# Hybrid encoder layer on one core: the Hyena filter's preparation moved under the projection, the v rows kept in DRAM meanwhile

**Profiler page.** The page is one execution under the profiler, slowest core; times in us unless marked ns, Lnnn a source line. Parts: engine busy times, 40 slices in busy tenths (PEclk is TensorE's granted clock), DMA queues, the critical chain, the costliest instruction groups (busy, mean ns, idle before and its releaser), DMA issues.

```text
span 1556.2 us, 18618 instructions
## 1 busy us (share of the span) xinstructions
PE 1472.1 (95%) x6900; PEld 1227.5 (79%) x6900; DVE 1183.0 (76%) x998; ACT 816.8 (52%) x760; POOL 164.4 (11%) x121
## 2 busy tenths in 40 slices
PE   7999999999999998998399999999999999999994
PEld 6788888887768886877288888888888888888884
DVE  5688888964376765333688888988888888888887
ACT  5322323113431322233177777777777777777775
POOL 1000001000011400001101100111101111011110
PEclk9999999999999999998599999999999999999997
DMA  7111223232352135645899999999999999999995
GB/s 226 55 41 39 70 55 106 84 109 75 95 183 75 47 108 176 231 155 205 298 347 362 375 384 375 376 377 375 380 378 376 376 375 371 385 376 376 375 364 221
DMA packets 220169, 379.58 MB, mean 244 GB/s; under 512 B 8507, under 2 KB 87419, under 8 KB 220124
## 3 DMA queue, kind: packets, MB, share of 16 engines
q1 hardware_dynamic: 212892, 352.74, 64.0%
q0 software_dynamic: 7232, 26.22, 5.6%
HBM read 344.32 MB, written 34.60 MB: 243 GB/s over the span
## 4 chain that ended last, share of the span: by engine, by line
PE 49%; DVE 1%; DMA 0%; ACT 0%; issue 0%; POOLq 0%; POOL 0%
PE ps L1610 16%; PE ps L1612 15%; PE ps L1611 15%; PE ps L1948 1%; PE ps L1942 1%; DVE final_rows L1566 1%; DMA slot_tokens<-tok_rows,rows_to_gather 0%; DVE expert_lo L1113 0%; ACT expert_hi L763 0%; POOLq L82 0%; DVE expert_out L1577 0%; DVE expert_out L1584 0%; DVE slot_tokens_T_lo L1113 0%; ACT slot_tokens_T_hi L763 0%; ACT L1091 0%
## 5 line engine op out<-in xcount | busy, mean ns | idle before, releaser
L1113 DVE TENSOR_TENSOR expert_lo<-expert_raw,expert_hi 128x2048 fp32r<-128x2048 f32 (+1 forms) x288 | 604.0, 2112 | 94.8 <-ACT expert_hi L763 93.4
L763 ACT ACTIVATE expert_hi<-expert_raw 128x2048 fp32r<-128x2048 f32 (+1 forms) x288 | 511.3, 1777 | 183.2 <-PE ps L1612 179.5
L1610 PE MATMUL ps<-expert_hi,slot_tokens_T_hi 128*128 128x512 f32 (+1 forms) x768 | 290.5, 378 | 4.7 <-DVE slot_tokens_T_lo L1113 2.4
L1612 PE MATMUL ps<-expert_hi,slot_tokens_T_lo 128*128 128x512 f32 (+1 forms) x768 | 285.9, 372 | 0.0
L1611 PE MATMUL ps<-expert_lo,slot_tokens_T_hi 128*128 128x512 f32 (+1 forms) x768 | 285.8, 372 | 0.0
L1610 PE MATMUL ps<-hT_hi,w_hi 128*128 128x512 f32 x576 | 226.7, 394 | 0.9 <-DVE hT_lo L1125 0.9
L1612 PE MATMUL ps<-hT_hi,w_lo 128*128 128x512 f32 x576 | 224.3, 389 | 0.0
L1611 PE MATMUL ps<-hT_lo,w_hi 128*128 128x512 f32 x576 | 224.1, 389 | 0.0
L1610 PEld LDWEIGHTS ps<-expert_hi,slot_tokens_T_hi 128*128 128x128 f32 x768 | 144.7, 188 | 28.3 <-issue 3.8
L1612 PEld LDWEIGHTS ps<-expert_hi,slot_tokens_T_lo 128*128 128x128 f32 x768 | 144.6, 188 | 20.5
L1147 DVE SCALAR_TENSOR_TENSOR conv_sum<-a_padded,small_params,conv_sum 128x1024 f32<-128x1024 f32 x120 | 158.1, 1317 | 3.4
(11 more groups left out here) (267 smaller groups left out, 1803.3 us busy)
## 6 DMA issues: line engine op xcount, KB each, us to landing
expert_raw<-in_w_gate SPq DMA_DIRECT2D x64, 1024.0 KB, 8.9
expert_raw<-in_w_up SPq DMA_DIRECT2D x64, 1024.0 KB, 9.5
expert_raw<-in_w_down SPq DMA_DIRECT2D x64, 1024.0 KB, 8.1
expert_raw<-in_w_gate SPq DMA_DIRECT2D x32, 768.0 KB, 6.9
expert_raw<-in_w_up SPq DMA_DIRECT2D x32, 768.0 KB, 6.9
expert_raw<-in_w_down SPq DMA_DIRECT2D x32, 768.0 KB, 9.2
w_raw<-in_w_in SPq DMA_DIRECT2D x36, 512.0 KB, 4.7
gate_in<-gate_spill SPq DMA_DIRECT2D x22, 512.0 KB, 3.8
```

The lines of the kernel that those rows point to most:

```text
L763: nc.scalar.activation(out, src, ACT.Copy, **scale).then_inc(s, 1)
L1113: V.tensor_tensor(out, src, high_part.bitcast(F32), ALU.subtract).then_inc(s, 1)
L1610: nc.tensor.matmul(out, a[0], b[0], start=first, stop=False)
L1612: return nc.tensor.matmul(out, a[1], b[0], start=False, stop=last)
```

**Starting point.**

| what | value |
|---|---|
| median of 3 runs | 1557.73 us (1556.47 to 1559.02) |
| the profiled execution's own time | 1558.06 us |
| its span in the profile | 1556.2 us |
| PE busy | 1472.1 us (95%) |
| DVE busy | 1183.0 us (76%) |
| ACT busy | 816.8 us (52%) |
| idle time of PE just before the largest group of expert matmuls (L1610, expert_hi with slot_tokens_T_hi) | 4.7 us in all |
| first matmul of the convolution's output product | 433.3 us from the start |
| first matmul of the Hyena branch's output product | 565.5 us from the start |

**Reference program.**

```python
z = jnp.einsum('bld,dc->blc', h, w_in) + b_in
a_in, hy_in, g_in = jnp.split(z, [2 * CONV_WIDTH, 2 * CONV_WIDTH + 3 * HYENA_WIDTH], axis=-1)
a = a_in[..., :CONV_WIDTH] * jax.nn.sigmoid(a_in[..., CONV_WIDTH:])
a = depthwise_conv(a, conv_dw_w, conv_dw_b)            # 31 taps
a = jax.nn.silu(layernorm(a, conv_ln_g, conv_ln_b))
y_a = a @ conv_w_out + conv_b_out
u = depthwise_conv(hy_in, hy_short_w, hy_short_b)
x0, x1, v = jnp.split(u, 3, axis=-1)
# filter: h = sin-MLP(position features) @ w4, (L, 2, 512); h *= decay; h /= sum(abs(h))
# kern = [h_fwd, 0, reversed h_bwd]; k_fft = rfft(kern)
v = x1 * v
v = long_conv(v, k_fft) + hy_skip * v                  # by FFT of length 2 L
y_b = (x0 * v) @ hy_w_out + hy_b_out
g_a, g_b = jnp.split(jax.nn.sigmoid(g_in), 2, axis=-1)
x = x + (g_a * y_a + g_b * y_b) @ w_o
x = x + expert_choice_moe(rmsnorm(x, norm2_g), router_w, exp_w_gate, exp_w_up, exp_w_down)
```

**Modification.** Before, the v rows stayed in SBUF through section 2. Now they are stored to DRAM early in section 2 (two stores of 2 MB) and loaded again, to another place, once PE is done with the projection. In the SBUF that this leaves free, the filter is prepared during section 2: the taps matmuls of all four tiles, their product with the decay, the folds, the even and odd sums, the absolute values and their norm, and the sums of the forward tables with their high and low parts. The norm's eight matmuls, each of 512 columns of absolute values against ones, become three sums on DVE and one more, followed by one matmul. After the projection, what is left of this are the high and low parts of two of the four even and odd tiles. The order of the output products changes: one of the convolution's eight comes ahead of the filter spectrum instead of four, and the others are placed between transforms. Several buffers change place, and SP's loads are put in another order.

```diff
-        EO = (at("even_odd_hi", 104, [P, LT, 2, DC], F32R), at("even_odd_lo", 24, [P, LT, 2, DC], F32R))
+        EO = (at("even_odd_hi", 104, [P, LT, 2, DC], F32R), at("even_odd_lo", 120, [P, LT, 2, DC], F32R))
+        VAGAIN = (at("v_again_hi", 8, [P, TT, DC], F32R), at("v_again_lo", 24, [P, TT, DC], F32R))
...
+        TAPS_BANK = (2, 4, 6, 2)
+        TAPS_AFTER = {(2, 1, 2): 0, (2, 1, 3): 1, (2, 2, 0): 2, (2, 2, 2): 3}
+        TAPS_TAKEN = {(2, 2, 1): 1, (2, 2, 2): 2, (2, 2, 3): 3, (2, 3, 1): 4}
+        NORM_AFTER, NORM_TURNED_AFTER = (2, 3, 1), (2, 3, 2)
...
# SP
+                if (s, i, j) == (2, 0, 0):
+                    sp.wait_ge(vT_lo, 2 * KC)
+                    for part in range(2):
+                        sp.dma_start(v_dram[part, :, :, :], VT[part][:].bitcast(F32)).then_inc(x0_stored, 16)
...
+            sp.wait_ge(w_used, NU)
+            for part in range(2):
+                sp.dma_start(VAGAIN[part][:].bitcast(F32), v_dram[part, :, :, :]).then_inc(taps_in, 16)
+            for n in range(4, KD):
+                load_out(n)
...
# DVE, within the units of section 2
+                if (s, i, j) == (2, 1, 3):
+                    taps_times_decay(0)
+                    taps_times_decay(1)
+                if (s, i, j) == (2, 2, 0):
+                    fold(0)
+                    even_odd(0, 0)
+                    even_odd(0, 1)
...
+                    add_abs(1)
+                    taps_times_decay(2)
...
+                    taps_times_decay(3)
+                    fold(1)
+                if (s, i, j) == SQUARES_AFTER:
+                    add_abs(2)
+                    add_abs(3)
+                    V.tensor_tensor(HF[0][:, 0:DC], HF[0][:, 0:DC], HF[0][:, DC:2 * DC], ALU.add).then_inc(abs_sum, 1)
+                    dve.wait_ge(abs_sum, 4)
+                    even_odd(1, 0)
+                    even_odd(1, 1)
...
# DVE, after the projection
+            even_odd_low(2)
+            even_odd_low(3)
             conv_gated(0)
-            even_odd(1, 0)
-            even_odd(1, 1)
             split_out(4)
-            conv_gated(1)
-            for part in range(2):
-                eo_low(HN - 1, part)
-            split_out(5)
-            conv_gated(2)
-            split_out(6)
...
# PE, within the units of section 2
+                if (s, i, j) in TAPS_AFTER:
                     pe.wait_ge(g_ready, 4 * i + j)
+                    taps(TAPS_AFTER[s, i, j])
+                if (s, i, j) == NORM_AFTER:
+                    pe.wait_ge(abs_sum, 4)
+                    pe.wait_ge(g_ready, 4 * i + j)
+                    nc.tensor.matmul(PS[:, 0, :], ONES[:], HF[0][:, 0:DC], start=True, stop=True).then_inc(norm_mm, 1)
...
# PE, after the projection
-            taps(2)
-            taps(3)
             pe.wait_ge(at_lo, KC)
             pe.wait_ge(g_ready, 4 * SECTIONS[2][0] - 1)
             out_unit(0, CONV_BANK[0])
-            pe.wait_ge(g_ready, 4 * SECTIONS[2][0])
-            out_unit(1, CONV_BANK[1])
-            pe.wait_ge(m_free, 1)
-            norm(0)
-            norm(1)
-            pe.wait_ge(m_free, 2)
-            out_unit(2, CONV_BANK[2])
-            norm(2)
-            norm(3)
-            pe.wait_ge(taps_ready, 3)
-            out_unit(3, CONV_BANK[3])
...
+            pe.wait_ge(taps_in, 64)
+            pe.wait_ge(m_free, 1)
             transform(0, 0)
-            pe.wait_ge(m_free, 3)
+            pe.wait_ge(g_ready, 4 * SECTIONS[2][0])
             transform(0, 1)
             pe.wait_ge(k_ready, 6)
-            out_unit(4, CONV_BANK[4])
+            out_unit(1, CONV_BANK[1])
...
             pe.wait_ge(u_used, 4)
-            out_unit(5, CONV_BANK[5])
+            out_unit(2, CONV_BANK[2])
...
             pe.wait_ge(u_used, 6)
+            out_unit(3, CONV_BANK[3])
+            back(1, 0)
+            back(1, 1)
+            pe.wait_ge(u_used, 7)
             transform(1, 3)
-            for f in range(LT):
-                back(1, f)
-            pe.wait_ge(u_used, 7)
+            pe.wait_ge(m_free, 4)
+            out_unit(4, CONV_BANK[4])
+            back(1, 2)
+            pe.wait_ge(u_used, 8)
+            out_unit(5, CONV_BANK[5])
+            back(1, 3)
+            pe.wait_ge(m_free, 5)
             out_unit(6, CONV_BANK[6])
```

More of the change, by code:

```diff
@@ L147, in hybrid_encoder_kernel @@
         ROW_INDEX = at("reversed_rows", 7.625, [P, HN], U32)
-        FOLD = [at(f"folded_taps{i}", 40 + 4 * i, [P, 2 * DC]) for i in range(2)]
-        ALPHA = [at(f"alpha{s}", 124 + 8 * s, [P, KC, H]) for s in range(2)]
-        UNFOLDED = at("unfolded", 136, [P, 2, KC, L])
+        FOLD = [at(f"folded_taps{i}", 144 + 4 * i, [P, 2 * DC]) for i in range(2)]
+        ALPHA = [at(f"alpha{s}", 12 + 8 * s, [P, KC, H]) for s in range(2)]
+        UNFOLDED = at("unfolded", 24, [P, 2, KC, L])
         DECAY = at("decay", 193, [P, LT, DC])
         W4 = at("w4", 201.25, [FFN, 2 * DC])
-        HF = [at(f"filter_taps{i}", (80, 84, 56, 60)[i], [P, 2 * DC]) for i in range(LT)]
-        HSUM = [at(f"filter_even_odd{i}", (64, 48)[i], [P, 2 * DC]) for i in range(2)]
-        HABS = [at(f"filter_abs{i}", (68, 52)[i], [P, 2 * DC]) for i in range(2)]
+        HF = [at(f"filter_taps{i}", (136, 140, 140, 132)[i], [P, 2 * DC]) for i in range(LT)]
+        EO_SUM = at("even_odd_sum", 120, [P, LT, 2, DC])
         SKIPN = at("skip_times_norm", 193, [P, DC])
@@ L167, in hybrid_encoder_kernel @@
         YV = [at(f"spectrum_sum{i}", 201 + 2 * i, [P, DC]) for i in range(2)]
-        UB = (at("hyena_out_hi", 120, [P, 2, KC, L], F32R), at("hyena_out_lo", 136, [P, 2, KC, L], F32R))
+        UB = (at("hyena_out_hi", 8, [P, 2, KC, L], F32R), at("hyena_out_lo", 24, [P, 2, KC, L], F32R))
         CSUM = at("channel_tile_sum", 152, [P, 2, L])
-        LNSQ = [at(f"ln_square{i}", (152, 156, 160, 201.25)[i], [P, 2, L]) for i in range(KC)]
+        LNSQ = [at(f"ln_square{i}", (152, 156, 160, 164)[i], [P, 2, L]) for i in range(KC)]
         LNRS = at("ln_rstd", 164, [P, 2, L])
@@ L184, in hybrid_encoder_kernel @@
                     for j, k in enumerate(wo_at)]
-        X2 = at("x2_rows", 120, [P, TT, D])
-        XRES = [at(f"x_again{i}", 112 + 2 * i, [P, 512]) for i in range(4)]
+        X2 = at("x2_rows", 8, [P, TT, D])
+        XRES = [at(f"x_again{i}", 144 + 2 * i, [P, 512]) for i in range(4)]
         TOK = [at(f"tok_rows{i}", 152 + 4 * i, [P, D]) for i in range(2)]
@@ L190, in hybrid_encoder_kernel @@
         SQOUT2 = at("square2_out", 172, [P, 512])
-        ROWS = [at(f"affinity_rows{i}", 112 + 2 * i, [48, L]) for i in range(3)]
-        raw_at = [174, 182, 190, 198, 8, 16, 24, 32, 64, 72, 80, 88, 96, 104, 112, 120, 128, 164]
+        ROWS = [at(f"affinity_rows{i}", 144 + 2 * i, [48, L]) for i in range(3)]
+        raw_at = [174, 182, 190, 198, 64, 72, 80, 88, 96, 104, 112, 120, 128, 8, 16, 24, 32, 164]
         EARLY = 4
@@ L514, in _ @@
                     load_out(2 * j + 1)
-                if s == 2 and i == SECTIONS[2][0] - 1 and j == 2:
-                    sp.wait_ge(w_used, used_count((s, i, j)))
+                if (s, i, j) == (2, 3, 0):
+                    sp.wait_ge(w_lo, split_count((2, 3, 3)))
                     for n, table in enumerate((cosine, sine)):
                         sp.dma_start(TABLE_RAW[n][:], table[0:H, :].rearrange("(t p) n -> p t n", p=P)).then_inc(table_in, 16)
-            for n in range(4, KD):
-                load_out(n)
+                    sp.wait_ge(taps_ready, LT)
+                    sp.dma_start(SKIP[:], hy_skip.to_broadcast([P, DC])).then_inc(skip_in, 16)
             def load_conv_gate(c):
@@ L536, in _, with keep_conv, load_x0 @@
                                  table.rearrange("(t p o) n -> o p t n", o=2, p=P)[o, :, :, 0:H]).then_inc(table_in, 16)
[L537 to L555, removed]
+            def keep_conv(c):
+                sp.wait_ge(m_free, c + 1)
+                sp.dma_start(gate_dram[CONV_ORDER[c], :, :],
+                             GIN[c % 2][:].rearrange("p s n -> p (s n)")).then_inc(g_stored[c % 2], 16)
+                sp.wait_ge(g_stored[c % 2], 16 * (KD + c // 2 + 1))
+                load_conv_gate(c + 2)
+            def load_x0(s):
+                sp.dma_start(X0[:], x0_dram[:, :, s * L:(s + 1) * L].rearrange("k p n -> p k n")).then_inc(x0_in, 16)
+            keep_conv(0)
+            sp.wait_ge(k_ready, 2 * LT)
+            load_x0(0)
+            keep_conv(1)
+            load_out(KD)
+            load_out(KD + 1)
+            keep_conv(2)
+            load_out(KD + 2)
+            keep_conv(3)
+            load_out(KD + 3)
+            sp.wait_ge(ub_lo, KC)
+            load_x0(1)
+            keep_conv(4)
+            keep_conv(5)
+            load_out(KD + 4)
+            load_out(KD + 5)
             def load_gate(dt):
@@ L571, in _ @@
                 load_gate(dt)
-                if 3 <= dt < KD - 1:
-                    load_wo(dt - 3)
+                if dt == 1:
+                    load_out(KD + 6)
```

(191 more changed lines are left out.)

73 lines of the change are left out of this document (25 added, 48 removed).

**Effect.** Faster: a run takes 1.2% less time than it did.

| kernel | median us | runs | ratio to the kernel before, 95% interval |
|---|---|---|---|
| before | 1558.38 | 4 | |
| after | 1541.47 (1538.91 to 1545.39) | 4 | 0.9883 (0.9865 to 0.9900) |

By the ratio the change made the kernel 1.17% faster, some 18 us (16.9 us by the medians), where 11 us were forecast. The profiled execution of the kernel after has a span of 1541.4 us, 14.8 us less than the one of before.

The account below looks back on a forecast made before the run. PE was taken to bound the kernel where the change acts, but not by its products alone; 11 us behind the projection plus 2 in the transforms less 2 of new waits gave about 11 us: 1547 us, range 1541 to 1554.

Parts of the forecast that it names:

- The late loads: Output weights and w_o, re-ordered: only a risk of coming late, one way to about 1562 us; slower had chance 0.07.
- The preparation's own gain, 11 us in all: Whole forecast: 11 us behind the projection, plus 2 in the transforms, less 2 for new waits, about 11 us.
- a term for new waits: Against the gain: 1 to 3 us, from the last even and odd tiles' split and v's 4 MB out and back.
- The norm's matmuls: Right after the projection, 7.2 us of PE; turned into one eighth of them, 6 us gone from PE.
- the old waits of 3.2 us behind the projection: PE's waits for DVE from 429 to 470 us, 3.2 us, which should go.
- 4.6 us in the transforms: PE's further waits in the transforms, 4.6 us, of which 2 us were expected back.
- all of the 27 us: DVE work ahead of the transforms, some 27 us, taken as gone from there.
- 13 (11 + 2): Forecast gains before new waits: 11 us right behind the projection and 2 us in the transforms.
- the way back of v, 4 MB: v stored and loaded again, 4 MB, the way back under some 27 us of PE work.
- The taps: Two tiles, 3.8 us behind the projection, only move under it, where PE is full too: nothing gained.
- The slow clock: Behind the projection, granted clock 0.89, some 3 us lost from 429 to 470 us; some 2 us should go.
- That the gain reaches the end: Experts are a PE stage with little idle time before them, so an earlier start reaches the end.

**Why the prediction was wrong.**

The main cause of the measured gain is not the one that the forecast named. The change has two parts whose gains add up within the noise. The one in its title, the filter's preparation moved under the projection (with a new order of the output products), is worth 7 us. The other, SP's earlier loads of the last output weights and of w_o, is worth 11 to 12 us: put alone on the kernel before it took the time from 1559.94 to 1548.31 us, and with it taken out of the kernel after, the ratio to the kernel before went from 0.9883 to 0.9956 (1552.11 us). The forecast was a gain of 11 us, 1547 us with a range of 1541 to 1554. The measured median of 1541.47 us lies at the edge of that range, but the ratio of 0.9883, taken of the 1557.73 us from which the forecast started, is 1539.5 us, a gain of 18 us and beyond it. With the late loads put back, the kernel's 1552.11 us lies inside the range: what carried the result out of it is the part that the forecast had at nothing.

- **The late loads: a term left out, and named with the wrong sign.** The forecast spoke of them only as a risk, that they might come late. It counted nothing as a gain, since it looked at the waits of PE from 400 to 600 us and stopped there. In the kernel before, PE waited 6.2 us for PSUM banks that DVE had not yet read, 1.3 us for an output weight and 0.7 us for a w_o tile between 600 and 640 us, 8.2 us in all, and the granted clock read 0.92 and 0.91 in two windows of 10 us there. These rows stand in the trace of the kernel before. The cause is a ring through three engines' programs. SP issued the load of an output weight only behind a wait for the mixing of an earlier tile (gated Hyena product added to the convolution's, then split). ACT and DVE split that weight ahead of the low part of the next mixed tile, and that low part is what SP waits for next (40.6 us of waits in 80 us). One turn took about 9 us (loads issued at 578.1, 586.8 and 595.8 us), while PE needs 5.4 us for an output product. So the mixing fell behind, and PE paid when the w_o product wanted the PSUM banks. With the loads early, the turns took 5.9 us, DVE waited 6.6 instead of 17.7 us for the high parts of these weights, and PE did not wait at all from 560 to 640 us.
- **The preparation's own gain, 11 us in all: right in kind, too large, by a term for new waits that was too small.** The norm's matmuls went, and the old waits of 3.2 us behind the projection and of 4.6 us in the transforms went whole, where only 2 of the latter were counted. DVE's busy time in the 30 us behind the projection fell from 26.7 to 9.9 us, not by all of the 27 us that the forecast took for gone. But the forecast allowed 1 to 3 us for new waits. There were 8.9 us of them, and slow clock behind each. With the old order of the late loads, the moved preparation made the kernel 6.9 us faster (ratio 0.9956), not 11. An estimate: each new wait taken out alone gave 3.7 and 6.6 us by the medians, so the move won some 17 us (6.9 + 3.7 + 6.6) before it paid for them, where the forecast had 13 (11 + 2). So two misses partly cancelled. No run has both waits out, or the old loads with one of them out.
- **The new wait of 6.2 us.** The forecast saw that the way back of v, 4 MB, hides under some 27 us of PE work, and it did: the second half landed 12.5 us after its issue at 445.4 us, PE read v first at 475.7 us, and never waited for it. It missed what else stands in the queue. One output weight of 256 KB was issued behind v, and DVE had its split ahead of the spectrum's arithmetic. DVE stood idle for 12.0 us. With this one load ahead of v and nothing else changed, the wait was gone and the kernel took 1534.90 us, with the DMA engines as full (383 GB/s) as in the kernel after (382 GB/s). The Trainium skill's page "DMA: Bandwidth & Descriptors", section "Queues, rings and completion order", says that on each DMA engine one queue's descriptors are consumed in ring order; the trace agrees, as the weight's high part started at 458.9 us behind v and at 448.4 us ahead of it.
- **The new wait of 2.7 us.** PE wanted the norm's row right at the end of a unit, while ACT had to evacuate that very unit and split two weights first. The forecast priced the norm's matmuls and not the hand-over between engines that it put into a full stream. With ACT's copy one unit earlier the wait was gone and the kernel took 1537.81 us, a gain whose interval overlaps that of the kernel after.
- **The taps.** "Only moved, nothing gained" held: 16 records of 0.49 us stand in the projection of the kernel after instead of 8, which is 4 of the 13.2 us by which its last group begins later.
- **The slow clock: right that part of it goes, wrong that little comes new.** Before, the granted clock read 0.50 around 433 us, behind a wait of 0.9 us and the taps. After, it read 0.55 from 427 to 433 us, behind the wait of 2.7 us, and 0.67 from 460 to 470 us, behind the wait of 6.2 us. Each of these last two stretches of slow clock was gone in the run that took out the wait ahead of it. So such a wait costs more than its own length where it stands: the one of 2.7 us cost 5.7 us there. Over the 30 us behind the projection the granted clock was 0.89 before and 0.89 after, so the 2 us that the forecast took from it did not come in that stretch.
- **That the gain reaches the end** held. The expert stage passed on what it was given: of 13.4 us at the last w_o group, 14.8 us were there at the end of the span.

**What to carry to other kernels.**

Read a diff that names one move for everything that it touches, and take the row of waits of the whole stretch up to the next stage, not only of the stretch that the title names: here 8 us of waits just behind it were worth more than the move itself. When loads are in one in-order queue, a load that waits for work done with an earlier one can close a ring with the engines that split it, and the cure is to issue it as soon as its buffer is free. When bulk traffic goes in front of small loads, find the small load that an engine has first in its program, since that engine stops there even if the value is needed much later.

**What the runs showed of the hardware.**

A pause of PE of 2.7 us and the eight tiny matmuls behind it (1.56 us), between stretches of full work, were followed by some 6 us in which the granted clock read its lower level (0.5 of full speed, 1.2 of 2.4 GHz). The eight tiny matmuls without the pause (1.05 us) left it at 1.00. After a pause of 6.2 us without such matmuls it read 0.67 in a window of 10 us. At the lower level matmuls of 512 columns started every 0.43 us instead of every 0.227 us, as in these rows of the kernel after (start us, listed us):

```profile
421.65 0.39 PE L1637 MATMUL ps<-hT_hi,w_hi 128*128 128x512 f32 x1
421.88 0.39 PE L1638 MATMUL ps<-hT_lo,w_hi 128*128 128x512 f32 x1
...
425.21 1.56 PE L1756 MATMUL ps<-small_params,norm_row 1*128 1x1 f32 x8 [2.71 <-ACT norm_row L914]
...
428.14 0.63 PE L1637 MATMUL ps<-hT_hi,w_hi 128*128 128x512 f32 x1
428.57 0.63 PE L1638 MATMUL ps<-hT_lo,w_hi 128*128 128x512 f32 x1
```

The Trainium skill's page "TensorE: Matmul & The Clock Gate", section "Wait — 56ns, not 53.3ns?", gives 426.7 ns between starts at 1.2 GHz and 215.7 ns at 2.4 GHz for 512 columns. The trace agrees for the lower level (0.43 us); for the upper one it shows 0.227 us, with a new weight load for each matmul.
